# A third of the last row sums on TensorE, and three output blocks finished during the fourth's sums

**Profile.** How to read it: one execution, slowest core, us unless ns; L and a number is a source line. 1 busy time by engine, 2 the same in 40 slices (tenths; PEclk the granted TensorE clock), 3 DMA queues, 4 the chain that set the end, 5 groups by cost and what they waited for, 6 DMA issues and landing times.

```text
span 1816.6 us, 20598 instructions
## 1 busy us (share of the span) xinstructions
PE 1587.5 (87%) x7052; PEld 1173.0 (65%) x7052; DVE 1299.7 (72%) x2421; ACT 547.3 (30%) x1337; POOL 656.9 (36%) x533
## 2 busy tenths in 40 slices
PE   3998999998998996999997999998999989999800
PEld 1787877776776996888886888887444434444300
DVE  5766456667555698999997688889566656666698
ACT  2432244443722642111111788886000000000001
POOL 1000000000001565733556365565554445444572
PEclk8998999999999998999998999999999999999955
DMA  8424311123431433999999699999999999999994
GB/s 320 161 94 153 147 63 55 67 96 140 152 115 70 175 140 118 392 388 364 380 399 376 245 340 344 342 356 344 365 409 409 409 412 410 409 409 409 409 386 196
DMA packets 124231, 498.18 MB, mean 274 GB/s; under 512 B 13920, under 2 KB 14176, under 8 KB 113760
## 3 DMA queue, kind: packets, MB, share of 16 engines
q0 software_dynamic: 73728, 268.47, 38.3%
q1 hardware_dynamic: 50400, 228.41, 33.4%
HBM read 492.11 MB, written 4.72 MB: 273 GB/s over the span
## 4 chain that ended last, share of the span: by engine, by line
PE 34%; DVE 25%; DMA 22%; ACT 5%; issue 5%; POOL 3%; DVEq 2%; ACTq 1%; POOLq 0%; SPq 0%
DMA ring<-in_up,idx 20%; PE bank L761 9%; PE bank L496 6%; PE bank L498 6%; PE bank L497 6%; DVE ring L1466 6%; DVE accum L1675 6%; POOL ring L1700 3%; PE bank L748 2%; DVE acc_ada L1124 2%; DMA raw<-in_ada 1%; DMA ring<-in_down,idx 1%; ACT h2T L1042 1%; ACT h2T L1047 1%; ACT whi L796 1%
## 5 line engine op out<-in xcount | busy, mean ns | idle before, releaser
L761 PE MATMUL bank<-h2T,stream 128*128 128x256 f32 x2048 | 452.6, 380 | 10.3 <-ACTq L1076 10.3
L774 PE MATMUL bank<-stream,wmat 128*128 128x512 f32 x1024 | 444.5, 597 | 12.6 <-DMA stream<-in_up 8.2
L1675 DVE SCALAR_TENSOR_TENSOR accum<-ring,share,accum 128x1024 f32<-128x1024 f32 x256 | 328.9, 1285 | 168.4 <-DMA ring<-in_up,idx 160.7
L761 PEld LDWEIGHTS bank<-h2T,stream 128*128 128x128 f32 x2048 | 386.1, 191 | 61.3 <-issue 10.7
L1700 POOL DMA_INDIRECT ring<-in_down,idx x256 | 319.8, 1249 | 264.7 <-DVE pre L1466 203.6
L774 PEld LDWEIGHTS bank<-stream,wmat 128*128 128x128 f32 x1024 | 196.1, 192 | 260.3 <-issue 246.7
L1700 POOL DMA_INDIRECT ring<-in_up,idx x256 | 258.2, 1009 | 243.5 <-DVE accum L1675 202.6
L1466 DVE CUSTOM_DVE_ANT_0 ring<-ring,h2row 128x1024 f32<-128x1024 f32 x256 | 310.0, 1239 | 28.6 <-DMA ring<-in_down,idx 22.4
L1710 POOL TENSOR_TENSOR wlo<-raw,whi 128x2048 fp32r<-128x2048 f32 x17 | 78.7, 4629 | 619.6 <-ACT whi L796 619.6
L496 PE MATMUL bank<-hT_hi,whi 128*128 128x512 f32 (+1 forms) x640 | 236.8, 370 | 38.8 <-issue 19.5
L498 PE MATMUL bank<-hT_hi,wlo 128*128 128x512 f32 (+1 forms) x640 | 225.8, 353 | 0.0
(11 more groups left out here) (212 smaller groups left out, 1635.4 us busy)
## 6 DMA issues: line engine op xcount, KB each, us to landing
stream<-in_downT SPq DMA_DIRECT2D x128, 512.0 KB
stream<-in_up SPq DMA_DIRECT2D x128, 512.0 KB
raw<-in_ada SPq DMA_DIRECT2D x24, 1024.0 KB, 5.3
raw<-in_w_query SPq DMA_DIRECT2D x16, 1024.0 KB, 4.9
raw<-in_w_xp SPq DMA_DIRECT2D x4, 1024.0 KB, 6.2
raw<-in_w_gateA SPq DMA_DIRECT2D x4, 1024.0 KB, 4.9
raw<-in_w_branchP SPq DMA_DIRECT2D x4, 1024.0 KB, 4.8
raw<-in_w_q SPq DMA_DIRECT2D x4, 1024.0 KB, 4.7
```

The source lines that it names most:

```text
L761: last = pe.matmul(bank[:, 4 + i % 2, 0:DT], stream[:, i % RING, k * P:(k + 1) * P], h2T[:, k, GB * P:S], start=(k == 0), stop=(k == KT - 1))
L774: last = pe.matmul(bank[:, 2 * tb + half, :], wmat[:, i, tb * P:(tb + 1) * P], stream[:, (ET + i) % RING, half * S:(half + 1) * S], start= ...
L1675: dve.scalar_tensor_tensor(accum[:, b, :], ring[slot][:, :], share[:, b, k:k + 1], accum[:, b, :], ALU.mult, ALU.add).then_inc(sum_done, 1)
```

**Old kernel.**

| | us |
|---|---|
| time, median of 3 (lowest to highest) | 1817.64 (1817.63 to 1821.27) |
| profiled execution: its own time, its span | 1818.49, 1816.6 |
| TensorE busy, share of the span | 1587.5, 87% |
| VectorE busy, share of the span | 1299.7, 72% |
| 256 row sums on VectorE (L1675), mean of one | 328.9, 1.285 |
| end of the last row sum | 1795.2 |
| square of one block with its read, ScalarE | 1.06 + 0.19 |
| table load, then the root of all four blocks, ScalarE | 1.28, 0.30 |
| reciprocal, VectorE | 0.18 |

**Computes.**

```python
def _peer_block(hb, ib, gb, down, up):
    u = down[ib]                                   # 128 experts per token (8 heads x 16)
    pre = jnp.einsum('td,thkd->thk', hb, u).astype(jnp.float32)
    w = (gb * jax.nn.gelu(pre, approximate=False)).astype(hb.dtype)
    return jnp.einsum('thk,thkd->td', w, up[ib])   # the weighted sum of 128 rows per token
...
        x = x + gate_f * peer(h2, peer_w_query[l], peer_sub_keys[l], peer_down[l], peer_up[l])

    return rms_norm(x, final_norm_gain)
```

**Modification.** Every third place from g = 181 to 247 (23 of them) is added by TensorE: ScalarE builds a diagonal matrix of the 128 shares, and TensorE multiplies it with the gathered rows into banks 4 and 5, in two matmuls of 512 columns. VectorE skips these places and adds the two banks to `accum` at g = 252. These matmuls stand in TensorE's program behind the dense stream. VectorE makes `yrow` of blocks 2, 3 and 0 ahead of places 184, 190 and 196 and scales them ahead of 204, 210 and 216; each block has a root of its own. Only block 1 is finished behind the last sum. GpSimd waits for the engine that had the slot.

```diff
+SUM_PE = tuple(range(181, 249, 3))
+SUM_JOIN = 252
+DIAG_LEAD = 4
+Y_AT = {184: 2, 190: 3, 196: 0}
+SQUARE_AT = {187: 2, 193: 3, 199: 0}
+SCALE_AT = {204: 2, 210: 3, 216: 0}
...
+def summed(g):
+
+    if g in SUM_PE:
+        return "pe", SUM_PE.index(g) + 1
+    return "dve", g + 1 - sum(1 for m in SUM_PE if m <= g)
...
             pe.wait_ge(tile_used, 2 * ET)
             pe.sem_inc(psum_done, 1)
+            for n, g in enumerate(SUM_PE):
+                slot = g % URING
+                pe.wait_ge(diag_ready, n + 1)
+                pe.wait_ge(ring_in[slot], 16 * (len(at_slot[slot]) + g // URING + 1))
+                for half in range(2):
+                    last = pe.matmul(bank[:, 4 + half, :], diag[:, n % 2, :], ring[slot][:, half * S:(half + 1) * S],
+                                     start=(n == 0), stop=(n == len(SUM_PE) - 1))
+                last.then_inc(pe_summed, 1)
...
-            for tb in (2, 3, 0, 1):
-                act.wait_ge(y_ready, (tb + GB) % TB + 1)
+            def square(tb, n):
+
+                act.wait_ge(y_ready, n)
                 act.activation(junk[:, :], yrow[:, tb, :], ACT.Square, accum_out=fin_ss[:, 0, tb:tb + 1])
                 act.drain()
-            act.activation(fin_ss[:, 1, :], fin_ss[:, 0, :], ACT.Sqrt, bias=eps_t[:, :], scale=1.0 / D)\
-               .then_inc(ss_ready, 1)
...
+                act.activation(fin_ss[:, 1, tb:tb + 1], fin_ss[:, 0, tb:tb + 1], ACT.Sqrt, bias=eps_t[:, :],
+                               scale=1.0 / D).then_inc(ss_ready, 1)
+
+            act.wait_ge(share_ready, 1)
+            for g in range(SUM_PE[0] - DIAG_LEAD, GB * P):
+                if g + DIAG_LEAD in SUM_PE:
+                    n = SUM_PE.index(g + DIAG_LEAD)
+                    if n >= 2:
+                        act.wait_ge(pe_summed, n - 1)
+                    act.activation(diag[:, n % 2, :], ident, ACT.Copy, bias=0.0,
+                                   scale=share[:, 1, g + DIAG_LEAD - P:g + DIAG_LEAD - P + 1]).then_inc(diag_ready, 1)
+                if g in SQUARE_AT:
+                    square(SQUARE_AT[g], sorted(SQUARE_AT).index(g) + 1)
+            square(1, TB)
...
+            def y_make(tb):
+
+                if tb == 2:
+                    dve.wait_ge(fin_in, 48)
+                    dve.wait_ge(psum_done, 1)
...
             for g in range(GB * P):
                 b, k, slot = g // P, g % P, g % URING
+                if g in Y_AT:
+                    y_make(Y_AT[g])
+                if g in SCALE_AT:
+                    scale_out(SCALE_AT[g], sorted(SCALE_AT).index(g) + 1)
+                if g == SUM_JOIN:
+                    dve.wait_ge(pe_summed, len(SUM_PE))
+                    dve.tensor_tensor(accum[:, 1, :], bank[:, 4:6, :].rearrange("p a b -> p (a b)"), accum[:, 1, :],
+                                      ALU.add)
+                    dve.drain()
+                if g in SUM_PE:
+                    continue
                 dve.wait_ge(ring_in[slot], 16 * (len(at_slot[slot]) + g // URING + 1))
...
+            y_make(1)
+            scale_out(1, TB)
...
                 if g >= URING:
-                    pool.wait_ge(sum_done, g - URING + 1)
+                    who, n = summed(g - URING)
+                    pool.wait_ge(pe_summed if who == "pe" else sum_done, n)
```

More of the change, by code:

```diff
@@ L225, in layer @@
         gel_tmp = place("gel_tmp", [P, 2, DT], f32, low[0] - 2)
+        diag = place("diag", [P, 2, P], f32, low[0] - 2)
         rope_at = low[0]
@@ L415, in layer @@
         sum_done = sem("sum_done")
+        pe_summed = sem("pe_summed")
+        diag_ready = sem("diag_ready")
+        share_ready = sem("share_ready")
         psum_done = sem("psum_done")
@@ L437, in layer, with place_down @@
         N_MEAN = dict(norm1=0, norm2=1)
+        down_slot, down_round, down_prior = [], [], []
+        at_slot = [[] for _ in ring]
+        def place_down():
+            late = LATE_DOTS + len(STEP_SLOTS)
+            for g in range(GB * P):
+                slots = EARLY_SLOTS if g < EARLY_DOTS else STEP_SLOTS if g < late else range(URING)
+                slot = min(slots, key=lambda n: at_slot[n][-1] if at_slot[n] else -1)
+                down_prior.append(at_slot[slot][-1] if at_slot[slot] else None)
+                down_slot.append(slot)
+                down_round.append(len(at_slot[slot]) + 1)
+                at_slot[slot].append(g)
+        place_down()
         @block.sync
@@ L1671, in _ @@
                 dve.drain()
[L1672 to L1681, removed]
+            dve.sem_inc(share_ready, 1)
+            def y_make(tb):
+                if tb == 2:
+                    dve.wait_ge(fin_in, 48)
+                    dve.wait_ge(psum_done, 1)
                 src = accum[:, tb, :] if tb < GB else \
@@ L1687, in _, with scale_out @@
                    .then_inc(y_ready, 1)
[L1688 to L1691, removed]
+            def scale_out(tb, n):
+                dve.wait_ge(ss_ready, n)
+                dve.reciprocal(fin_ss[:, 2, tb:tb + 1], fin_ss[:, 1, tb:tb + 1])
+                dve.drain()
                 dve.scalar_tensor_tensor(yrow[:, tb, :], yrow[:, tb, :], fin_ss[:, 2, tb:tb + 1],
                                          gain_row[:, :], ALU.mult, ALU.mult).then_inc(out_ready, 1)
+            for g in range(GB * P):
+                b, k, slot = g // P, g % P, g % URING
+                if g in Y_AT:
[6 more added lines that the diff above has]
+                                      ALU.add)
+                    dve.drain()
+                if g in SUM_PE:
+                    continue
+                dve.wait_ge(ring_in[slot], 16 * (len(at_slot[slot]) + g // URING + 1))
+                dve.scalar_tensor_tensor(accum[:, b, :], ring[slot][:, :], share[:, b, k:k + 1], accum[:, b, :],
+                                         ALU.mult, ALU.add).then_inc(sum_done, 1)
+                dve.drain()
+            y_make(1)
+            scale_out(1, TB)
         @block.gpsimd
```

**Effect.** New time over old: 1.0095, so slower.

| | us |
|---|---|
| before, median of 4 (lowest to highest) | 1818.26 (1817.63 to 1821.27) |
| changed, median of 4 (lowest to highest) | 1836.03 (1834.85 to 1837.42) |
| ratio, 95% interval | 1.0095 (1.0079 to 1.0111) |
| profiled execution of the changed kernel: its own time, its span | 1835.96, 1833.8 |

The changed kernel is 17.8 us slower. That is about 1%, and the whole interval of the ratio lies above 1.

What follows compares the result with a forecast made beforehand. It took TensorE's unbroken stream until 1721.2 us and full transfers to bind, with VectorE's sums back to back from 1714.05. Summing to 1813.7 plus a 9.2 tail gave span 1823, time 1824 us, range 1818 to 1835.

Steps and rivals of the forecast that it cites:

- the stop of the gathers: At place 181, behind TensorE's stream: gathers stop at 189 and start again at about 1723.2 us, with 66 remaining.
- The tail: Behind the last sum, only one block is left to finish: 9.2 us in place of 21.4.
- The rate after the restart: The 66 gathers left after the stream: 524 KB at 409 GB/s is 1.28 us each, taken as 1.30.
- The restart: Gathers issue again after the stream's end at 1721.2 plus one diagonal sum, four passes of 0.43: about 1723.2 us.
- From the last issue to the end of summing: At the end: last landing near 1810.5; seven sums and the join take 11 us against 7.8 of arrivals; ends near 1813.7.
- TensorE's clock: Diagonal sums after the stream: at the lower clock one takes 3.44 us against 3.84 for three arrivals, just enough.
- The other way it could have come out, 1820 us,: After the restart, gathers alone reach 418 GB/s, 1.254 us each, and land sooner: 1820 us; chances: same 0.18, faster 0.07.
- the intended gain: Behind the last sum: the shorter tail saves 12 us, outweighed by about 18.5 us of later summing.

**Why the prediction was wrong in its size and right in its direction.**

**The main cause, the stop of the gathers, was seen and is shown.** The prediction said that place 181, the first of the row sums given away, belongs to TensorE, whose diagonal sums stand behind the whole dense stream, that GpSimd issues in order, and that gathers therefore stop near 1681 and start again near 1723. In the changed kernel GpSimd waits 43.8 us for TensorE and issues again at 1725.1. With TensorE's places moved to 205 and later, and the block work to 208 and later, the stop is gone and the kernel takes 1805.9 us, 10.6 less than before, where the change as made takes 1836.0 and 17.8 more. With only one of the two moved it stays at 1838.2 or 1840.3. The stop is what makes the change slower: it ends the summing at 1825.1 in place of 1795.8.

The Trainium skill says the same of the queues, in "PSUM — Partial Sum Buffer", "Engine vs sequencer instructions": those of ScalarE, VectorE and GpSimd are strict FIFO, and matmuls start and complete in program order. This trace agrees: the rows of place 182, gathered after those of place 181, were summed at 1683.0, but the matmuls of place 181 begin at 1722.9, 0.30 us after the stream's last.

**The tail was right.** Predicted 9.2 us behind the last sum in place of 21.4; measured 8.7. The per-block root needs no table load in the tail, since the load came with the first block's root at 1728.1.

**The rate after the restart is the step that failed.** The prediction took 1.30 us for a gather, from the bytes: 524 KB at the 409 GB/s that the transfers had reached, a little less. Measured from the first issue to the last: 92.5 us for 65 steps, 1.42 each, which is 8.0 us more. The limit is not the transfers but GpSimd, which issues one gather after the other and is held up by VectorE while it does. An issue takes 0.94 us at best and 1.09 on average, and 0.30 lies between two. The 92.5 us are 61.0 for 65 issues at their best, 19.2 for the gaps, 2.5 of waits for TensorE, and 9.7 by which 37 of the issues are longer than 0.94. Each of these 37 begins while VectorE is inside an operation with two inputs in SBUF, and ends 0.81 us after that operation ends. Two rows of the changed kernel show one: the sum ends at 1749.66, the issue at 1750.47.

```profile
1748.38 1.28 DVE L1745 SCALAR_TENSOR_TENSOR accum<-ring,share,accum 128x1024 f32<-128x1024 f32 x1 [0.89 <-DMA ring<-in_up,idx]
...
1748.61 1.86 POOL L1756 DMA_INDIRECT ring<-in_up,idx  x1 [0.30 <-issue]
```

By these figures, as an estimate, GpSimd without the holds would need 0.94 + 0.30 = 1.24 us for a gather, less than the 1.28 that the bytes ask for. With the three early stores held back until the end the pace did not change (93.1 us, 12.3 of them such holds), although the transfers moved 361 or 362 GB/s from 1740 to 1800, where the changed kernel moved 393 to 414: they had room. The Trainium skill, in "Perfetto Trace Analysis", "What “DMA-bound” means", names this case: a queue that is solid with DMA slices is generating descriptors, not moving data. This trace agrees: between 63 of the 66 issues and the one ahead there are only the 0.30 us, and a gather takes 1.42 us where the bytes ask for 1.28.

**Two smaller terms had the same sign.** The restart came at 1725.1, not 1723.2 (+1.9): the stream ended 1.4 later in this execution, and the first diagonal sum took 1.97 and not 1.72. From the last issue to the end of summing it took 7.5 us where 6.0 had been put in (+1.5). A gather lands later than was reckoned: the first after the restart was issued at 1725.1 and its sum began at 1729.8, 4.7 later and not 2.8, and the one issued at 1811.2, on which the last sums wait, began to be summed 5.8 later. The three terms make 11.4 us, from 1813.7 to 1825.1. With the tail 0.5 shorter the span is 10.9 longer than the 1822.9 that the terms gave, and the time, 1836.0, lies just above the range of 1818 to 1835.

**TensorE's clock cost little.** The prediction reckoned 3.44 us for a diagonal sum at the low clock, against 3.84 for three arrivals, and called it just enough. A diagonal sum took 1.95 us at the full clock and 3.75 at the low one (the granted clock was 0.70 to 1.00 in the stretches from 1730 to 1815). Four of them stand in the chain of waits between 1790.9 and 1804.8, and GpSimd waited 2.5 us in all for such sums.

**The other way it could have come out, 1820 us,** needed gathers that run faster alone than beside the stream, at 1.254 us each. They took 1.42.

**Why the intended gain did not come from the sums.** With TensorE's sums late enough, the last gather is issued at 1784.3, and at 1783.9 before: relieving VectorE did not bring it forward. What VectorE still does goes on holding the issues: the last 46 are held 6.3 us in all with TensorE's sums and 6.2 before. With no diagonal sums and the blocks finished early the time is that of before (ratio 0.9997), as VectorE then ends its sums 9.1 us later for a tail that is 12.7 shorter (1795.2 to 1804.3; 21.4 to 8.7). Only both together, behind the stream, turn the shorter tail into 10.6 us of time.

**What to carry to other kernels.**

When part of a ring's consumption goes to another engine, look at where that engine's program stands when the first such slot comes up: a producer that issues in order stops for the whole ring, and here the stop, which one slot is enough to cause, cost 29 us of summing. The same holds for a wait that is put into the consumer's loop before the thing it waits for can be true. And when a binding engine is relieved, price the next limit by its own rows: the issuing engine's duration, its gap and what other engines add to it, not only bytes over bandwidth.

**What was not expected of the hardware.**

- The duration of a gather's issue on GpSimd goes with what VectorE has in hand when the issue begins. The seven traces hold 1792 gathers of rows of `up`. 1370 of their issues took 0.93 to 0.98 us. Each of the other 422 began inside a VectorE operation with two inputs in SBUF and ended 0.81 to 0.83 us after that operation did, so that they took up to 1.98 us. Nine issues began 0.20 to 0.27 us before the end of a VectorE operation that reads a bank in PSUM and one tile in SBUF; they took 0.94 and were not held. Nor was an issue held that began before the sum beside it, or within 0.07 us of that sum's start: one at 1691.78 before the change took 0.94, with a sum from 1691.81 on. The Trainium skill, in "GPSIMD Engine Reference", "Specifications", has GpSimd's SBUF interfaces as shared with VectorE, with contention when a VectorE instruction has two SBUF inputs. The traces agree.

- So VectorE set the pace of the kernel before at its end, and GpSimd followed. From 1714 on VectorE's sums ran 1.377 us apart and waited for no row. The 46 issues from 1722.0 to 1783.9 each ended 0.81 us after the end of a sum, and the next began 0.30 later: 1.377 per gather as well.

These two rows give the two durations: an issue of the kernel with only the block work moved, while VectorE is idle, and then the last 46 issues of the kernel before, all held.

```profile
1729.31 0.94 POOL L1756 DMA_INDIRECT ring<-in_up,idx  x1 [0.31 <-issue]
```

```profile
L1700 POOL DMA_INDIRECT ring<-in_up,idx x46: 1067/1072/1077, 1722.0 to 1783.9; - x46
```

- The busy share of the transfer engines says little about their limit. It was 0.99 at 361 GB/s with the stores held back and 1.02 at 414 GB/s in the changed kernel.
